# Placing the filler products of an attention stage, and the page copies ahead of it, anew

## What was changed

The counts of pieces per step change, and three new places for pieces are added: ahead of the wait for the compressed keys (-2), behind the first turned sample output, and before and behind the second. The copy of the first half row is VectorE's in the new version. Before, no piece stood in steps 20, 21, 30 and 31; now each step from 12 to 31 has one, the steps 2, 3, 5 and 11 lose two each, and steps 33, 34, 36 and 37 none is left. Of the 16 pages, two are laid out before the reciprocal of the head scales and the last four before rotary product 2.

```diff
--- before.py
+++ after.py
@@ -81,8 +81,9 @@
 LSPLIT = GSPLIT + KC
 FRESH = [n for at, slots in ((0, 3), (VSPLIT, 2), (OSPLIT, 2), (LSPLIT, SRING)) for n in range(at, at + slots)]
 GATE_PARTS = 4
-GATE_COUNT = {**{k: 4 for k in range(-1, 6)}, **{k: 2 for k in range(6, 12)}, **{k: 1 for k in range(12, 20)},
-              **{k: 1 for k in range(22, 30)}, 33: 2, 34: 2, 36: 2, 37: 2}
+BEHIND_TURN, BEFORE_END, BEHIND_END = "turned", "last", "end"
+GATE_COUNT = {-2: 6, -1: 2, 0: 4, 1: 4, 2: 2, 3: 2, 4: 4, 5: 2, **{k: 2 for k in range(6, 11)}, **{k: 1 for k in range(12, 32)},
+              35: 2, BEHIND_TURN: 2, BEFORE_END: 2, BEHIND_END: 2}
 GATE_PIECES = [(e, c) for e in range(2 * KC) for c in range(GATE_PARTS)]
 GATE_AT, at = {}, 0
 for k, count in GATE_COUNT.items():
@@ -1213,6 +1214,8 @@
                 if k - 1 in ENDS:
                     if STEPS[k - 1][0] is None:
                         turn_output(STEPS[k - 1][1])
+                        for e, c in GATE_AT[BEHIND_TURN]:
+                            gate_piece(e, c)
                     pe.wait_ge(hb_ready, since(layer, hb_ready, outputs_before(k)))
                 pe.wait_ge(t_free[x % 2], since(layer, t_free[x % 2], x // 2 + 1))
                 if br == 0:
@@ -1289,10 +1292,12 @@
                 if c == GATE_PARTS - 1:
                     mm.then_inc(gate_done, 1)
 
-            for e, c in GATE_AT[-1]:
+            for e, c in GATE_AT[-2]:
                 gate_piece(e, c)
             pe.wait_ge(cmp_ready, since(layer, cmp_ready, 1))
             att_scores(2)
+            for e, c in GATE_AT[-1]:
+                gate_piece(e, c)
             for k in range(NSTEP):
                 (samp_turn if STEPS[k][0] is None else att_turn)(k)
                 if k + 3 < NSTEP:
@@ -1301,7 +1306,11 @@
                     gate_piece(e, c)
                 (samp_out if STEPS[k][0] is None else att_out)(k)
 
+            for e, c in GATE_AT[BEFORE_END]:
+                gate_piece(e, c)
             turn_output(1)
+            for e, c in GATE_AT[BEHIND_END]:
+                gate_piece(e, c)
             pe.wait_ge(exp_done, since(layer, exp_done, NSTEP))
             pe.wait_ge(hb_ready, since(layer, hb_ready, len(ENDS)))
             for m in range(KC):
@@ -1610,6 +1619,9 @@
             for k in range(NSTEP):
                 for e in halves_ended(k - 1) if k else []:
                     gate_out(e)
+                if k == ENDS[TT] + 2:
+                    for e in halves_ended(BEHIND_TURN):
+                        gate_out(e)
                 if k and k - 1 in ENDS:
                     outputs(k - 1)
                 if k + 1 < NSTEP:
@@ -1639,9 +1651,9 @@
                     act.wait_ge(s_done, since(layer, s_done, LAST_PROMPT + 1))
                     act.wait_ge(qb_ready, since(layer, qb_ready, 1))
                     split_high(LSPLIT + k - LAST_PROMPT - 1)
-            for e in halves_ended(NSTEP - 1):
+            outputs(NSTEP - 1)
+            for e in halves_ended(BEHIND_END):
                 gate_out(e)
-            outputs(NSTEP - 1)
 
             act.wait_ge(nsa_stored, since(layer, nsa_stored, 48))
             split_high(LSPLIT + 2)
@@ -1946,16 +1958,17 @@
             dve.wait_ge(raw_ready, since(layer, raw_ready, 1))
             arrange_next(4)
             split_low(SPLIT["k", 3] + 2)
+            arrange_next(2)
             read_out(layer, dve, ("mn", 0))
             dve.reciprocal(scales, scales).then_inc(scale_ready, 1)
+            arrange_next(2)
             rope(4)
             arrange_next(2)
             rope(1)
             arrange_next(2)
             rope(5)
-            arrange_next(2)
+            arrange_next(4)
             rope(2)
-            arrange_next(6)
             split_low(GSPLIT)
             rope(3)
             split_low(GSPLIT + 1)
@@ -2039,6 +2052,12 @@
                                        bc(con("rowm").unsqueeze(1), [P, 3, NH]), ALU.mult))
                 ins = dve.tensor_reduce(gsel[:, hb, :], gtmp[:, :, :], AX.X, ALU.add)
                 link(ins) if hb == 0 else ins.then_inc(gs_read, 1)
+            for e in halves_ended(-2):
+                m, a = divmod(e, 2)
+                if layer:
+                    dve.wait_ge(x_spilled, 16 * layer)
+                dve.wait_ge(gate_done, since(layer, gate_done, e + 1))
+                dve.tensor_copy(xT[:, m, a * NHALF:(a + 1) * NHALF], ps[:, 0, 0:NHALF]).then_inc(gate_free, 1)
             weight_and_max(0, None)
             weight_and_max(1, 2)
             for k in range(NSTEP):
```

## The program it belongs to

```python
def compress(raw, pe, w1, w2):
    ch = raw[:, :n_chunk * CMP_STRIDE].reshape(B, n_chunk, CMP_STRIDE, N_KV, HEAD_DIM)
    blocks = jnp.concatenate([ch[:, :-1], ch[:, 1:]], axis=2) + pe[None, None, :, None, :]
    hid = jax.nn.gelu(jnp.einsum('bnlgd,lde->bnge', blocks, w1))
    return jnp.einsum('bnge,ef->bngf', hid, w2)

def layer_step(x, pos, W, l, conv_buf, C0, n0, m0, nsa_fn):
    h = rmsnorm(x, W['norm1_g'][l])
    u, v, o, ig, fg, q, kv, ng, ga, gb = split_cols(h @ W['w_in'][l])
    ...
    h_b, win_new = nsa_fn(q, q_rot, pos, k_cmp, v_cmp, k_sel, v_sel, k_win, v_win, gates)
    merged = jax.nn.sigmoid(ga) * (h_a @ W['w_branch_a'][l]) + jax.nn.sigmoid(gb) * (h_b @ W['w_branch_b'][l])
    x = x + merged.astype(x.dtype) @ W['w_out'][l]
    x = x + (jax.nn.silu(g_ff) * u_ff) @ W['w_ffn_down'][l]
```

## Where the time went without the edit

| what | before |
|---|---|
| time, median of 3 (lowest to highest) | 1933.77 us (1931.8 to 1933.99) |
| time of the profiled execution; its span | 1933.83 us; 1932.2 us |
| TensorE matmul busy | 1870.4 us (97%) |
| VectorE busy | 1012.4 us (52%) |
| ScalarE busy | 667.5 us (35%) |
| GpSimd busy | 111.8 us (6%) |
| chain that ended last | TensorE 89%, VectorE 4%, ScalarE 3%, issue 2%, DMA 2% |

### One profiled run, no edit

One profiled execution on the slowest core, in us unless ns is written; L12 is line 12 of the kernel. 1 busy time (PEld: TensorE's weight loads), 2 busy tenths in 40 slices (PEclk: granted clock), 3 DMA queues, 4 the chain that ended last, 5 costly groups with the idle time before them and its releaser, 6 DMA issues.

```text
span 1932.2 us, 34409 instructions
## 1 busy us (share of the span) xinstructions
PE 1870.4 (97%) x14314; PEld 1723.8 (89%) x14314; DVE 1012.4 (52%) x1760; ACT 667.5 (35%) x1301; POOL 111.8 (6%) x167
## 2 busy tenths in 40 slices
PE   8999899989999999999999998999999999999996
PEld 6888887679999999999988887776899999999996
DVE  7556756744464442444475566577445644334434
ACT  3523247752242221222234231677422322122221
POOL 0022230000000000000001122200000000000000
PEclk9999899999999999999999999999999999999998
DMA  6223471013322223222242235600233222222221
GB/s 221 85 79 105 143 237 62 12 51 111 106 88 88 88 88 103 88 88 88 66 169 69 83 125 169 203 23 12 81 111 101 84 89 89 88 88 90 90 82 47
DMA packets 52476, 187.77 MB, mean 97 GB/s; under 512 B 7138, under 2 KB 7170, under 8 KB 51746
## 3 DMA queue, kind: packets, MB, share of 16 engines
q1 hardware_dynamic: 40178, 142.74, 22.0%
q0 software_dynamic: 8624, 35.96, 5.8%
q10 hardware_dynamic: 3520, 6.87, 1.2%
HBM read 172.68 MB, written 17.00 MB: 98 GB/s over the span
## 4 chain that ended last, share of the span: by engine, by line
PE 89%; DVE 4%; ACT 3%; issue 2%; DMA 2%; POOLq 0%; POOL 0%; SPq 0%; DVEq 0%; ACTq 0%
PE ps L874 57%; PE ps L900 3%; PE ps L1157 2%; PE ps L1244 2%; PE ps L1138 2%; PE ps L1065 2%; PE ps L1286 2%; PE ps L1175 2%; PE ps L1067 2%; PE ps L1066 2%; PE ps L1288 1%; PE ps L1287 1%; PE ps L990 1%; PE ps L927 1%; DMA slab<-in_pages 1%
## 5 line engine op out<-in xcount | busy, mean ns | idle before, releaser
L874 PE MATMUL ps<-xh,late_w 128*128 128x272 f32 x3328 | 557.4, 288 | 1.8 <-ACT slab L1580 1.8
L1713 DVE TENSOR_TENSOR late_w<-ring,late_w 128x1024 fp32r<-128x1024 f32 x180 | 220.6, 1225 | 556.9 <-ACT late_w L1369 556.9
L874 PEld LDWEIGHTS ps<-xh,late_w 128*128 128x128 f32 x3328 | 469.9, 188 | 2.3 <-issue 2.1
L1369 ACT CAST late_w<-ring 128x1024 fp32r<-128x1024 f32 x180 | 188.6, 1048 | 632.6 <-PE ps L874 632.6
L874 PE MATMUL ps<-xl,late_w 128*128 128x272 f32 x1664 | 343.1, 288 | 0.0
L874 PEld LDWEIGHTS ps<-xl,late_w 128*128 128x128 f32 x1664 | 261.5, 189 | 0.0
L874 PE MATMUL ps<-ah,late_w 128*128 128x272 f32 x1408 | 234.7, 288 | 0.0
L874 PEld LDWEIGHTS ps<-ah,late_w 128*128 128x128 f32 x1408 | 198.7, 188 | 0.0
L874 PE MATMUL ps<-mh,late_w 128*128 128x272 f32 x576 | 98.7, 288 | 0.0
L1553 ACT ACTIVATE slab<-ps,stat 128x31 f32<-128x31 f32 (+5 forms) x204 | 84.1, 445 | 5.6 <-PE ps L1157 5.4
L1563 ACT ACTIVATE slab<-slab,stat 128x128 f32<-128x128 f32 (+4 forms) x140 | 69.1, 550 | 46.7 <-DVE stat L2023 46.4
(11 more groups left out here) (339 smaller groups left out, 3171.2 us busy)
## 6 DMA issues: line engine op xcount, KB each, us to landing
ring<-in_W SPq DMA_DIRECT2D x258, 512.0 KB, 3.5
slab<-in_pages POOLq DMA_DIRECT2D x64, 128.0 KB, 3.0
slab<-in_c POOLq DMA_DIRECT2D x8, 512.0 KB, 5.1
out_sC<-slab POOLq DMA_DIRECT2D x8, 512.0 KB, 4.5
slab<-in_win POOLq DMA_DIRECT2D x2, 2048.0 KB, 8.0
out_oldwin<-in_cwin POOLq DMA_DIRECT2D x2, 2016.0 KB, 15.0
slab<-spread_kept ACTq DMA_DIRECT2D x8, 288.0 KB, 3.7
xT<-in_xT SPq DMA_DIRECT2D x8, 272.0 KB, 6.4
```

Of the source, the lines that this page charges most:

```text
L874: mm = pe.matmul(out[:, a, :], w[:, k * P:(k + 1) * P], x[:, a * NHALF:(a + 1) * NHALF], start=start, stop=stop)
L1369: act.copy(hi, ring[:, u % RING, 0:hi.shape[1]]).then_inc(wh_ready, 1)
L1713: dve.tensor_tensor(lo, ring[:, u % RING, 0:hi.shape[1]], hi.bitcast(F32), ALU.subtract).then_inc(wl_ready, 1)
```

## Expected

TensorE was taken to bound the kernel, so only its idle and lower-clock time could be won. Pages 5 us, head 4 us, steps 20 and 21 2 us, samples nothing: 11 us, so 1923 us, range 1912 to 1933.

## Measured

New time over old: 0.9918, so faster.

The changed kernel takes 1916.55 us (median of 4 runs, 1915.43 to 1918.6) against 1933.7 us before: 17.15 us less, a ratio of 0.9918 with a 95% interval of 0.9906 to 0.9929.

A forecast was written before the change was run, and what follows sets the result against it.

The forecast's parts named there:

- The pages: Before the compression: earlier page copies shorten TensorE's 12.4 us wait, part returning as a new wait; 2.5 us a layer, 5 us.
- The head: Start of the attention: four more pieces close most of TensorE's idle time and lower-clock loss; 2 us a layer, 4 us.
- The middle steps: Steps 20 and 21, where VectorE sets the pace: two pieces fit TensorE's 1.7 us idle time; 1 us a layer, 2 us.
- The samples: Sample steps: nothing gained; pieces behind the turned output fill waits, but two delay the turn and emptied steps wait for ScalarE.
- The way to the slow side: Sample steps and late ring slot cost about 3 us a layer each, ScalarE passes delay on: 1938 us; chance of slower 0.08.
- the ring slot: Compression: the third weight waits for the slot the delayed gate-weight split frees; feared at about 3 us a layer.
- ScalarE's delay: Attention: ScalarE, waiting for gate pieces, passes its lateness on; no size of its own, part of reaching 1938 us.

## Afterwards

### Why the prediction was right, and where its terms were off

The main cause of the 17.15 us: filler pieces left steps where TensorE was never idle for places where it waited. TensorE was busy for 24.00 of 24.00 us in steps 1 to 5 of layer 0, six pieces left them, and that stretch became 4.55 us shorter in each layer. At the head of the attention four more pieces cost less than nothing: that stretch became 0.85 us shorter with them in it. All pieces at their new places, with the pages in their old order, took 11.3 us off; the page order alone took 5.65 us off. The sum is 17.0 us. By the traces before and after, steps 1 to 5 and the later prompt steps together gave 5.5 us a layer and the head 0.85 us, and the samples took 1.0 us back on the mean of the two layers.

- **The range and the direction were right.** 1923 us was forecast with 1912 to 1933, and 1916.55 us came out. The gain of 11 us was too small by 6 us.

- **The pages: right in mechanism, and in size as far as the runs tell.** The forecast was 5 us net, with a new wait for the third compression weight behind the delayed split. The page order alone gave 5.65 us, with an interval of 3.5 to 7.5 us. In the changed kernel the wait ahead of the compression fell from 12.4 to 5.2 us, and a wait of 3.3 us for the weights appeared; the chain of waits runs through the delayed split (1.23 us) and a weight load of 3.73 us behind it. These waits make 3.9 us net; what the rest is stays open.

- **The head: the mis-sized term.** The forecast counted 2 us a layer, half of the idle time (2.0 us) and lower clock (2.2 us) found there. With only the head changed, by eight pieces there and two fewer in steps 2 and 3 each, the kernel took 1925.73 us, 7.4 us less and not 4. The step that failed is the halving: the forecast said that four more pieces close most of these 4.2 us, less a short wait for VectorE's copy, and counted 2 us. In fact nearly all of it went: the idle time at the head fell from 2.04 to 0.63 us, the rest being that wait, and the clock was 1.00 in both windows of 8 us. The head and the steps that lost the pieces became 3.9 us shorter together (0.88 and 3.03 us in layer 0). The forecast also took the lower clock from one window alone, 0.73 over 8 us; the window before it, at 0.84, was counted as idle time only. A sharper count would have started from the steps that lose pieces: they gave 1.5 us for each pair.

- **The clock at the head is a cost of its own, and this was tested.** With 24 matmuls more in each layer, whose result nobody reads, the head had no gap and a granted clock of 1.00 (2.4 GHz), and the kernel took 1929.12 us, 4.0 us less than without this work, with an interval of 1.7 to 5.4 us. Before, TensorE had idled for 0.62 and 1.41 us there, and then ran with a mean granted clock of 0.73, a mixture of 1.2 and 2.4 GHz. The Trainium skill ("TensorE: Matmul & The Clock Gate", section "What's actually happening") says that "the default state is throttled, and activity releases the throttle"; this pair of runs agrees, as activity without use was enough. The other kernels bear it out: in the six passes through the head without the added pieces or matmuls (two layers each of the kernel before, of the one with the pages alone and of the one with the middle steps alone) the clock fell every time (0.76 or 0.87 on the mean of the stretch from the first gate piece to step 1), and in the ten passes with them it never did (1.00). How much it fell differs: with the same 2.0 us of idle time that stretch had 0.76 and took 14.0 us in the kernel before, and 0.87 and 12.85 us with the page order alone.

- **The middle steps: too narrow.** The forecast saw 1 us a layer, at steps 20 and 21 alone. With two pieces fewer in steps 5 and 11 each and one in each of 20, 21, 30 and 31, each layer became 2.43 us shorter up to the samples, so the term should have been 4.9 us and not 2. What was left out is that step 5 is one of those in which TensorE sets the pace, and that its idle time behind step 9 (0.26 and 0.92 us in layer 0) would close as well. That kernel's own time was 1930.62 us, only 1.6 us less, because the samples behind those steps then ran at 1.2 GHz for longer and took 1.4 us more in each layer, though nothing was moved there; it is the inconclusive one of the runs.

- **The samples: forecast as nothing, and a small loss.** The new places cost 1.24 us in layer 0 and 0.73 us in layer 1, and with those eight pieces back in their old steps the stretch took 21.97 us in both layers, as in the kernel before. Without pieces in steps 33 and 34 TensorE waited 1.70 and 2.29 us for ScalarE's evictions, and its idle time in the whole stretch was 5.43 us in layer 0 against 4.57 us with the pieces back. The rest of the loss is the clock, 0.85 on the mean against 0.92. That the new places bring the lower clock is not shown: in the kernel in which only the middle steps were changed the pieces stood in their old steps, the idle time was 4.59 us, and the mean clock was 0.85 all the same. The time of the kernel with the pieces back, 1915.26 us, is 1.3 us below that of the changed one, which is within the measurement.

- **The way to the slow side** named the right places, the sample steps and the ring slot, and had their cost too high: 3 us a layer each was feared, and about 1 us each came (1.24 and 0.73 us in the samples; 0.79 us in layer 0 from the start of the compression to the first gate piece). Nor does its sum come out of its terms: 11 us of gains less 12 us of these costs is some 1935 us, and the way to 1938 us had no priced term but ScalarE's delay.

With the measured sizes the sum is 5.65 + 7.4 + 4.9 - 2.0 = 16.0 us of the 17.15 us. The rest of about 1 us is not assigned; it is no more than the times vary from run to run.

### What to carry to other kernels

Filler work is worth moving even where the engine that does it is 97% busy: find the steps in which it never idles, take the filler from there, and put it where it waits, since a piece that fills a wait can cost nothing, as at the head, and a piece on the path costs its full length, here 0.75 us. A gap on TensorE is to be priced with the clock behind it: read the granted clock in the windows after each gap, and count the gap's own time and the slow time together. When filler leaves a place that waits for other engines, expect the gap to grow there, as in the sample steps. And read the stretches that were not changed as well: here the clock in them moved by 1 to 3 us between single executions, in either direction, as much as one part of the change is worth.

### What was not expected of the hardware

A kernel got 4.0 us faster by 48 matmuls that compute nothing, as said above: 1929.12 against 1933.15 us.

The same idle time did not always bring the lower clock. In the kernel before, steps 20 to 22 had 1.70 us of idle time in 9 us, and the granted clock was 1.00 in them and in the 9 us behind; in the kernel with only the pages changed, the same instructions left 1.71 us of idle time, and the clock behind them was 0.81, in layer 0, and the stretch took 1.46 us longer. No step there was changed. Of the eight passes through these steps in the four profiled kernels without pieces in steps 20 and 21, five showed the lower clock, and one of them, in the kernel with only the head changed, lost 3.00 us; of the eight passes in the four kernels with a piece in each, none did. So these pieces also close a gap that brings the lower clock in some executions, as far as sixteen passes show. Single runs of the kernel in which only the middle steps were changed lay up to 10.5 us apart (1923.67 to 1934.16), more than the 4.2 us between the runs of the kernel before beside them (1930.56 to 1934.72); that the clock's falls are what spreads them was not tested.

A start at the full clock did not shorten the compression in the changed kernel. It had a mean granted clock of 0.93 from there to the first gate piece in layer 0 and of 1.00 in layer 1, and took 23.51 and 23.56 us: with 0.91 us of waits for weights in the first and 2.37 us in the second, the loads set its end.
